# Attention scores of two heads in plain float32, each head in its own 64x64 quarter of TensorE's array

## The chip, the cores and the metric

The kernel runs on the 8 NeuronCores of one Trainium2 chip. Each core computes 128 of the 1024 tokens, and no core talks to another. The metric is the device time of the slowest core in microseconds (us). Engines are TensorE (PE, its weight loads are PEld), VectorE (DVE), ScalarE (ACT), GpSimd (POOL) and SyncE (SP), which issues nearly all DMAs.

## The reference

Two layers: one of attention, one of convolution. Only the attention of the first layer is touched. For 16 heads of 64 dims and three groups of (window, dilation):

```python
WIN_DIL = ((128, 1), (512, 4), (2048, 16))
q = _apply_rope(qkv[:, :, 0], cos, sin)      # t1, t2 = halves of the head's 64 dims
k = _apply_rope(qkv[:, :, 1], cos, sin)      # concat(t1*cos - t2*sin, t2*cos + t1*sin)
for g, (window, dilation) in enumerate(WIN_DIL):
    o_g, lse_g = _dilated_window_attention(q[:, :, g], k[:, :, g], v[:, :, g], dilation, window // dilation)
wts = softmax(stack(lses)); o = sum(wts * stack(outs))      # all in float32
```

A softmax per group, weighted by the groups' sums of exponentials, is one softmax over the keys of all three groups, and that is how the kernel computes it.

## The kernel before

Each core holds a window of 1024 tokens, ordered by residue (token index mod 4), and computes 160 queries: its 128 and the 32 before them, 40 of each residue. Features lie in the partitions. The attention loop goes over 8 pairs of heads (`hp`), 128 feature rows each. A pair has eleven chunks of projections (`CHUNK_LIST`): keys of group 2 in two chunks of 512 columns ("2a", "2b"), its queries (160 columns), keys of group 1 in two chunks of 336, its queries, keys of group 0 (288), its queries, and three chunks of values.

Keys and values are projected in three passes: weights and activations are each split into a high part (float32r, rounded) and a low part (what is left), and the products high x high, low x high and high x low are summed (`three_passes`, lines 145 to 147). ScalarE makes the high part of a weight (L187), GpSimd the low part (L193). Queries are projected in plain float32 (L493), which the trace shows as two records a matmul. Three PSUM banks (`bank_p`) take the chunks in turn: a projection waits until the chunk three places before it was read (`new_chunk`).

VectorE rotates each key and query chunk (`turn`): one multiplication by the cosines (L948, 128 partitions), then the multiplications by the sines into the other half (L951). The weight columns of keys and queries are reordered so that the first halves of both heads' dims fill partitions 0 to 63 and the second halves 64 to 127; a sine multiplication takes 64 partitions, so there are two. For key chunks GpSimd adds the two parts (`rotate`): for groups 0 and 2 in three instructions (high part L893, sum L895, low part L897), for group 1 in one (L899). For query chunks VectorE adds (L961), and writes the queries twice side by side, once with the other head's partitions multiplied by zero and once with its own (L966), in groups 0 and 2 also their low parts (L972).

Scores (`scores`) are made for one residue `s` at a time: 80 rows (2 heads x 40 queries) by 712 keys (288 of group 0, 168 of group 1, 256 of group 2) in `bank_s`. The two heads share all 128 partitions, and the zeros keep them apart. Groups 0 and 2 take three passes, group 1 one plain float32 matmul (L518). Then, for each residue, VectorE adds the masks (L997, L998), takes the maximum (L1000) and makes the bias (L1002), ScalarE takes the exponential with its sum (L767), VectorE divides (L1009), TensorE turns the 80 rows in six transposes (L528, L531) into `bank_t`, ScalarE copies them out with a scale (L779, L787), and TensorE multiplies groups 0 and 1 with the values (`times_v`, L547, L553). These take half the array each: 64 columns of it for each head, both into one bank, `bank_o`. Group 2 is finished after the loop, in `mix` (L633: 64 rows of the array for each half of the keys, two banks) and `third_group` (L650: 64 columns a head).

Every engine runs its instructions in the order written. TensorE's order interleaves two pairs. After the first key chunk of pair `hp` it computes the scores of residue 2 of pair `hp - 1`, after the second chunk those of residue 3; then the other projections, with turns of the previous pair's residues 0 and 1 behind the fourth and the fifth chunk, the first product with the values behind the sixth, the turns of residues 2 and 3 behind the seventh and the eighth, the second product behind the first value chunk, and the pair's own scores of residues 0 and 1 behind the last two value chunks. VectorE's order follows it: after the first chunk's rotation it divides residue 1 and masks residue 2, after the second it divides residue 2 and masks residue 3, then comes the first query chunk. ScalarE takes the exponentials of residues 2 and 3 ahead of the copies of residues 0 and 1. A score waits until the mask addition of the residue before has read `bank_s`; the first product with the values waits until ScalarE has copied residues 0 and 1.

Of the kernel before, what the change touches and what calls it, by code (L numbers as in the profile page):

```python
# [20 lines left out]
F32R = mybir.dt.float32r  # L21
# [6 lines left out]
P = 128  # L28
# [24 lines left out]
NROW = 2 * NQL  # L53
NK0 = RES * L0
# [30 lines left out]
NCONST = 7  # L85
# [37 lines left out]
def f(ap):  # L123
    return ap.bitcast(F32)
# [106 lines left out]
def attention(nc, a, keep):  # L231
# [17 lines left out]
    IN_PART_CHUNKS = [c for c in KEY_CHUNKS if CHUNKS[c][1] != 1]  # L249
    NKHI = len(IN_PART_CHUNKS)  # L250
    QSTEPS = 5
# [5 lines left out]
    with ExitStack() as ctx:  # L257
# [7 lines left out]
        prob = [places[0:NROW, at_prob + s * NKEY:at_prob + (s + 1) * NKEY] for s in range(RES)]  # L265
# [13 lines left out]
        IN_PARTS = (0, 2)  # L279
        keys, queries = {}, {}  # L280
        for g, n in enumerate((NK0, RES * L1, SEQ)):
            for table, name, shape in ((keys, "keys", [P, n]), (queries, "queries", [P, RES, NROW])):
                table[g] = [m.sb(f"{name}{g}_{part}", shape, F32R) for part in ("hi", "lo")] if g in IN_PARTS else m.sb(f"{name}{g}", shape)
# [5 lines left out]
        top = [m.sb(f"top{s}", [NROW, 1]) for s in range(RES)]  # L289
        bias = [m.sb(f"bias{s}", [NROW, 1]) for s in range(RES)]  # L290
        den = [m.sb(f"den{s}", [NROW, 1]) for s in range(RES)]
        rstd = m.sb("rstd", [P, SEQ])
        warm = m.sb("warm", [P, 1])

# [41 lines left out]
        s_khi = m.sem("keys_hi_and_sum")  # L336
        s_qhi = m.sem("queries_hi_and_sum")
# [38 lines left out]

        def qstep(hp, c):
            return QSTEPS * hp + {2: 0, 1: 2, 0: 3}[CHUNKS[c][1]]

# [48 lines left out]
        with nc.Block() as block:  # L428
# [27 lines left out]
            def _(pe):  # L456
# [50 lines left out]
                def scores(hp, s):  # L507
                    n = 4 * hp + s
                    pe.wait_ge(s_rot, NKC * (hp + 1))
                    pe.wait_ge(s_rotq, NG * (hp + 1))  # L510
                    wait(pe, s_mask, n)
                    for g, at, k in ((0, KX0, slice(0, NK0)), (1, KX1, slice(s * L1, (s + 1) * L1)), (2, KX2, slice(s * NL, (s + 1) * NL))):
                        c = S_AT + at
                        out = bank_s[0:NROW, c:c + k.stop - k.start]
                        if g in IN_PARTS:
                            last = three_passes(pe, out, [part[:, s, :] for part in queries[g]], [part[:, k] for part in keys[g]])
                        else:
                            last = pe.matmul(out, queries[g][:, s, :], keys[g][:, k], start=True, stop=True)  # L518
                    last.then_inc(s_sc, 1)

                def transpose(hp, s):
                    at, reader = turn_half(hp, ("p", s))
                    pe.wait_ge(s_norm, 4 * hp + s + 1)
                    pe.wait_ge(*reader)
                    square = keep.ident[0:NROW, 0:NROW]
                    for i in range(NTILE):
                        size = min(P, KX2 - i * P)
                        pe.transpose(bank_t[0:size, at + i * NROW:at + (i + 1) * NROW], prob[s][:, i * P:i * P + size], square)  # L528
                    for t in range(NPAIR):
                        i = NTILE + t  # L530
                        last = pe.transpose(bank_t[:, at + i * NROW:at + (i + 1) * NROW], prob[s][:, KX2 + t * P:KX2 + (t + 1) * P], square)  # L531
# [351 lines left out]
            def _(pool):  # L883
                def rotate(hp, j):
# [6 lines left out]
                    if g in IN_PARTS:  # L891
                        hi, lo = (part[:, to] for part in keys[g])
                        pool.tensor_tensor(hi, cos_part, sin_part, ALU.add).then_inc(s_khi, 1)  # L893
                        pool.wait_ge(s_khi, 2 * NKHI * hp + 2 * IN_PART_CHUNKS.index(c) + 1)
                        pool.tensor_tensor(cos_part, cos_part, sin_part, ALU.add).then_inc(s_khi, 1)  # L895
                        pool.wait_ge(s_khi, 2 * NKHI * hp + 2 * IN_PART_CHUNKS.index(c) + 2)
# [10 lines left out]

                pool.tensor_copy(select.rearrange("p r (g i) -> p r g i", g=4),
# [24 lines left out]
            def _(dve):  # L933
                def turn(hp, c):
# [8 lines left out]
                    else:  # L943
                        cos_part, sin_part = query_part(hp, c), q_turned
                        wait(dve, s_qhi, qstep(hp, c))
# [3 lines left out]
                    for i in range(2):  # L949
                        here, there = slice(HD * i, HD * (i + 1)), slice(HD * (1 - i), HD * (2 - i))  # L950
# [3 lines left out]
                def rotate_queries(hp, c):  # L954
# [3 lines left out]
                    g = CHUNKS[c][1]  # L958
                    n = qstep(hp, c)
                    q_straight = query_part(hp, c)  # L960
                    dve.tensor_tensor(q_straight, q_straight, q_turned, ALU.add).then_inc(s_qhi, 1)  # L961
                    dve.wait_ge(s_qhi, n + 1)
                    for e in range(2):
                        at, mine = slice(e * NQL, (e + 1) * NQL), keep.consts[:, 5 + e:6 + e]
                        to = queries[g][0] if g in IN_PARTS else queries[g]
# [861 lines left out]
```

## Time and profile before

| | us |
|---|---|
| median of 2 runs | 640.63 (640.27 to 641.0) |
| the profiled execution's own time | 640.29 |
| its span on the slowest core (core 5) | 638.5 |
| spans of the 8 cores | 622.5 to 638.5 |
| busy in the span: TensorE, VectorE, ScalarE, GpSimd | 612.8, 391.1, 272.9, 245.5 |

All rows below are of core 5. A matmul's duration in the trace reaches from its start to its result, and several are under way at once, so the speed of a stream is read from the distance of starts. A row of the timeline that merges several instructions ("x16") gives the start of the first and the time to the end of the last. "[1.31 <-X]" at the end of a row is idle time of the engine ahead of it and what ended it.

### The profile page before, as it was taken

The page shows a single profiled execution, that of the slowest core. Times are in us where ns is not written, and L with a number is a line of the kernel's source. Part 1 is how long each engine was busy: PE and PEld are TensorE (multiplying, and loading weights), DVE is VectorE, ACT ScalarE, POOL GpSimd, SP SyncE. Part 2 cuts the span into 40 slices and gives each one's busy share as a digit, 9 for nine tenths or more (in the row PEclk, how much of TensorE's full clock was granted, in tenths as well). Part 3 has the DMA queues.
Part 4 walks back from the last instruction along what each step waited for, and adds up shares of the span by engine and source line. Part 5 has one row for each costly group of instructions (what it writes and reads, how often), then busy time and mean ns, then how long its engine had stood idle before and what let it go on. Part 6 is the DMA issues. An engine that isn't in the chain of part 4 may idle for free. (4 is left out here: it accounts for less than half of the span.)

```text
span 638.5 us, 12220 instructions; the slowest of 8 cores (622.5 to 638.5 us)
## 1 busy us (share of the span) xinstructions
PE 612.8 (96%) x4652; PEld 576.0 (90%) x4652; DVE 391.1 (61%) x928; ACT 272.9 (43%) x683; POOL 245.5 (38%) x245
## 2 busy tenths in 40 slices
PE   2999999999999999999999999999999899999988
PEld 1589999999999999999999989998889898999988
DVE  3766387488488488488488488454551526995332
ACT  5743206406406406406406406247540534885431
POOL 3548245266256256256256256000000102993010
PEclk9999799999999999999999999999999998888878
DMA  8935012312312303303402303264669693767541
GB/s 235 328 110 177 22 41 93 132 33 101 133 31 103 132 28 108 132 26 124 116 22 111 133 16 118 100 191 132 209 211 283 216 257 124 213 195 211 184 138 33
DMA packets 24777, 84.63 MB, mean 133 GB/s; under 512 B 3056, under 2 KB 4752, under 8 KB 24592
## 3 DMA queue, kind: packets, MB, share of 16 engines
q1 hardware_dynamic: 24384, 83.73, 40.9%
q8 instruction: 37, 0.61, 0.4%
q10 hardware_dynamic: 336, 0.13, 0.1%
q14 instruction: 20, 0.16, 0.1%
HBM read 83.33 MB, written 0.52 MB: 131 GB/s over the span
## 5 line engine op out<-in xcount | busy, mean ns | idle before, releaser
L145 PE MATMUL all_bank_p<-layer_h_hi,all_w_hi 128*128 128x336 f32 (+2 forms) x480 | 167.1, 348 | 12.1 <-DVE layer_h_lo L1044 12.1
L146 PE MATMUL all_bank_p<-layer_h_lo,all_w_hi 128*128 128x336 f32 (+2 forms) x480 | 160.8, 335 | 0.0
L147 PE MATMUL all_bank_p<-layer_h_hi,all_w_lo 128*128 128x336 f32 (+2 forms) x480 | 160.7, 335 | 0.0
L193 POOL TENSOR_TENSOR all_w_lo<-all_w_raw,all_w_hi 128x1024 fp32r<-128x1024 f32 x39 | 92.9, 2381 | 115.5 <-ACT all_w_hi L187 115.5
L145 PEld LDWEIGHTS all_bank_p<-layer_h_hi,all_w_hi 128*128 128x128 f32 x480 | 91.4, 190 | 20.4 <-issue 14.1
L147 PEld LDWEIGHTS all_bank_p<-layer_h_hi,all_w_lo 128*128 128x128 f32 x480 | 91.3, 190 | 6.1
L146 PEld LDWEIGHTS all_bank_p<-layer_h_lo,all_w_hi 128*128 128x128 f32 x480 | 91.6, 191 | 5.2
L767 ACT ACTIVATE at_x_or_values_and_prob<-at_x_or_values_and_prob,at_bias 80x712 f32<-80x712 f32 x32 | 28.5, 892 | 144.1 <-DVE at_bias L1002 144.1
L951 DVE TENSOR_TENSOR at_rope_parts_or_mixed<-all_bank_p,all_sin 64x160 f32<-64x160 f32 (+3 forms) x120 | 69.5, 579 | 1.6
L948 DVE TENSOR_TENSOR at_rope_parts_or_mixed<-all_bank_p,all_cos 128x512 f32<-128x512 f32 (+2 forms) x37 | 27.4, 740 | 45.3 <-PE all_bank_p L147 40.1
L493 PE MATMUL all_bank_p<-all_h_queries,all_w_raw 128*128 128x160 f32 x368 | 54.4, 301 | 0.0
L893 POOL TENSOR_TENSOR at_keys_hi<-at_rope_parts_or_mixed 128x512 fp32r<-128x512 f32 (+1 forms) x24 | 26.8, 1119 | 65.2 <-DVE at_rope_parts_or_mixed L951 65.2
L493 PEld LDWEIGHTS all_bank_p<-all_h_queries,all_w_raw 128*128 128x128 f32 x368 | 50.7, 190 | 0.4 <-issue 0.4
L1554 POOL TENSOR_TENSOR ta_acc<-ta_acc,ta_tap 128x128 f32<-128x128 f32 x85 | 35.5, 455 | 37.3 <-ACT ta_tap L1460 37.2
L779 ACT ACTIVATE at_x_or_values_and_prob<-all_bank_t,at_rstd_of_keys 128x80 f32<-128x80 f32 (+1 forms) x128 | 30.9, 323 | 32.8 <-PE all_bank_t L531 32.3
L187 ACT ACTIVATE all_w_hi<-all_w_raw 128x1024 fp32r<-128x1024 f32 x40 | 42.1, 1053 | 3.7 <-PE all_bank_t L147 2.5
L997 DVE TENSOR_TENSOR at_x_or_values_and_prob<-all_bank_s,layer_mask 80x288 f32<-80x288 f32 x32 | 14.5, 454 | 46.7 <-PE all_bank_s L147 46.2
L1543 POOL MEMSET ta_warm<- 128x1 f32 x1 | 0.1, 98 | 97.4 <-POOLq L428 97.4
L1647 DVE SCALAR_TENSOR_TENSOR all_bank_o<-ta_u,all_chan,all_bank_o 128x128 f32<-128x128 f32 x131 | 35.8, 348 | 0.0
L787 ACT ACTIVATE at_deep_prob<-all_bank_t,at_rstd_of_keys 64x20 f32<-64x20 f32 x128 | 34.8, 272 | 1.2
L1009 DVE TENSOR_SCALAR at_x_or_values_and_prob<-at_x_or_values_and_prob,at_den 80x712 f32<-80x712 f32 x32 | 31.9, 996 | 1.1
L1460 ACT ACTIVATE ta_tap<-ta_u,all_chan 128x128 f32<-128x128 f32 x85 | 30.1, 395 | 0.6 <-POOL ta_acc L1554 0.3
(248 smaller groups left out, 1183.7 us busy)
## 6 DMA issues: line engine op xcount, KB each, us to landing
all_w_raw<-w SPq DMA_DIRECT2D x136, 512.0 KB, 4.9
all_w_raw<-xt SPq DMA_DIRECT2D x8, 512.0 KB, 3.6
at_x_or_values_and_prob<-xk SPq DMA_DIRECT2D x5, 512.0 KB, 10.2
ta_pp_weights<-pw SPq DMA_DIRECT2D x1, 1024.0 KB, 9.1
all_h_queries<-xq SPq DMA_DIRECT2D x1, 640.0 KB, 12.0
all_cos<-xk SPq DMA_DIRECT2D x1, 512.0 KB, 12.9
all_sin<-xk SPq DMA_DIRECT2D x1, 512.0 KB, 14.6
at_deep_prob<-xk SPq DMA_DIRECT2D x1, 512.0 KB, 15.3
```

The costliest lines, as they stand in the source:

```text
L145: pe.matmul(out, lhs[0], rhs[0], start=first, stop=False)
L146: pe.matmul(out, lhs[0], rhs[1], start=False, stop=False)
L147: return pe.matmul(out, lhs[1], rhs[0], start=False, stop=last)
L187: act.activation(self.hi[n % NW][:], self.raw[SPLIT[n] % NRAW][:], ACT.Copy).then_inc(self.s_hi, 1)
L193: eng.tensor_tensor(self.lo[n % NW][:], self.raw[SPLIT[n] % NRAW][:], f(self.hi[n % NW][:]), ALU.subtract).then_inc(self.s_lo, 1)
L493: last = pe.matmul(out[:, 0:NQ], w.whole(i, k), keep.hq[:, k, :], start=k == 0, stop=k == KC - 1)
L779: act.activation(probT[0:rows, s % 2, i * NROW:(i + 1) * NROW], bank_t[0:rows, at + i * NROW:at + (i + 1) * NROW], ACT.Copy, scale=rcol[0: ...
L787: last = act.activation(to, source, ACT.Copy, scale=rcol[rows, r:r + 1])
L951: last = dve.tensor_tensor(by_sub_residue(sin_part[there, 0:n], c), by_age(src[here, 0:n], c), sin[here], ALU.mult)
L1009: dve.tensor_scalar(prob[s][:], prob[s][:], den[s][:], None, ALU.mult).then_inc(s_norm, 1)
L1554: pool.tensor_tensor(sums[n % 2][:], sums[n % 2][:], tap[g % len(tap)][:], ALU.add).then_inc(s_padd, 1)
L1647: dve.scalar_tensor_tensor(dst, src, wk, dst, ALU.mult, ALU.add).then_inc(s_dtap, 1)
```

## The change

Keys and queries are kept in plain float32, with each head's 64 dims in their own order: one head in partitions 0 to 63, the other in 64 to 127, and in each the first 32 dims ahead of the last 32. A score of one group is two matmuls, one a head, with 64 rows and 64 columns of the array each; the output has 104 rows: 40 queries of one head in partitions 0 to 39, 24 rows that come from queries set to zero, 40 queries of the other in 64 to 103. The sine multiplications take 32 partitions each, so there are four. GpSimd makes each rotated key chunk in one addition, VectorE each query chunk. The zero masks, `s_khi`, `s_qhi` and the low parts go. Mask tensors, maxima, biases and sums have 104 rows. A transpose of the probabilities multiplies by a 104x104 permutation (`order`, made at the start on GpSimd), so the padding rows come out last and are overwritten by the next transpose.

```diff
+SROW = HD + NQL
-        prob = [places[0:NROW, ...
+        prob = [places[0:SROW, ...
-        IN_PARTS = (0, 2)
...
+            keys[g] = m.sb(f"keys{g}", [P, n])
+            queries[g] = m.sb(f"queries{g}", [P, RES, HD])
+        order = m.sb("rows_in_order", [P, SROW])
 def scores(hp, s):
+                    pe.wait_ge(s_qpad, NG)
+                    heads = [slice(e * HD, (e + 1) * HD) for e in range(2)]
                     for g, at, k in (...):
                         c = S_AT + at
-                        out = bank_s[0:NROW, c:c + k.stop - k.start]
-                        if g in IN_PARTS:
-                            last = three_passes(pe, out, [part[:, s, :] for part in queries[g]], [part[:, k] for part in keys[g]])
-                        else:
-                            last = pe.matmul(out, queries[g][:, s, :], keys[g][:, k], start=True, stop=True)
+                        for row in heads:
+                            last = pe.matmul(bank_s[row, c:c + k.stop - k.start], queries[g][row, s, :], keys[g][row, k], start=True, stop=True)
 def transpose(hp, s):
-                    square = keep.ident[0:NROW, 0:NROW]
+                    square = order[0:SROW, :]
-                        pe.transpose(bank_t[0:size, at + i * NROW:at + (i + 1) * NROW], prob[s][:, i * P:i * P + size], square)
+                        pe.transpose(bank_t[0:size, at + i * NROW:at + i * NROW + SROW], prob[s][:, i * P:i * P + size], square)
 def rotate(hp, j):
-                    if g in IN_PARTS:
-                        hi, lo = (part[:, to] for part in keys[g])
-                        pool.tensor_tensor(hi, cos_part, sin_part, ALU.add).then_inc(s_khi, 1)
-                        pool.tensor_tensor(cos_part, cos_part, sin_part, ALU.add).then_inc(s_khi, 1)
-                        pool.tensor_tensor(lo, cos_part, f(hi), ALU.subtract).then_inc(s_rot, 1)
-                    else:
-                        pool.tensor_tensor(keys[g][:, to], cos_part, sin_part, ALU.add).then_inc(s_rot, 1)
+                    pool.tensor_tensor(keys[g][:, to], cos_part, sin_part, ALU.add).then_inc(s_rot, 1)
+                for g in range(NG):
+                    pool.memset(queries[g][:, :, NQL:], 0.0).then_inc(s_qpad, 1)
+                for at, first, n in ((0, 0, NQL), (NQL, HD, NQL), (2 * NQL, NQL, HD - NQL)):
+                    pool.tensor_copy(order[:, at:at + n], keep.ident[:, first:first + n]).then_inc(s_order, 1)
 def turn(hp, c):
-                    for i in range(2):
-                        here, there = slice(HD * i, HD * (i + 1)), slice(HD * (1 - i), HD * (2 - i))
+                    part = HD // 2
+                    for i in range(4):
+                        here, there = slice(part * i, part * (i + 1)), slice(part * (i ^ 1), part * ((i ^ 1) + 1))
                         last = dve.tensor_tensor(by_sub_residue(sin_part[there, 0:n], c), by_age(src[here, 0:n], c), sin[here], ALU.mult)
 def rotate_queries(hp, c):
-                    dve.tensor_tensor(q_straight, q_straight, q_turned, ALU.add).then_inc(s_qhi, 1)
-                    for e in range(2):
...
-                        last = dve.tensor_scalar(to[:, :, at], like(q_straight, c), mine, None, ALU.mult)
-                    if g in IN_PARTS:
-                        for e in range(2):
...
-                            last = dve.scalar_tensor_tensor(queries[g][1][:, :, at], like(q_straight, c), mine, f(queries[g][0][:, :, at]),
-                                                            ALU.mult, ALU.subtract)
+                    dve.tensor_tensor(queries[CHUNKS[c][1]][:, :, 0:NQL], like_queries(query_part(hp, c)), like_queries(q_turned), ALU.add).then_inc(s_rotq, 1)
```

## Rows read from the trace of the kernel before

**Rows 1.** The page, span in 40 slices of 16 us: TensorE's granted clock in tenths.
```profile
PEclk9999799999999999999999999999999998888878
```

**Rows 2.** Busy time by engine, one stretch of the loop; clock, DMA share, GB/s last.
```profile
154.00:201.00 47.00, 47.00 (x349) 44.29 (x348) 33.03 (x72) 18.28 (x50) 23.02 (x17) 1.00 0.25 83
```

**Rows 3.** Timeline of TensorE, one pair: start us, us, engine line operation.
```profile
177.42 0.29 PE L145 MATMUL all_bank_s<-at_keys_hi,at_queries_hi 128*80 128x288 f32 x1
...
178.45 0.38 PE L504 MATMUL all_bank_t<-all_ident,at_v_turned_in 128*128 128x128 f32 x2
...
195.95 2.38 PE L493 MATMUL all_bank_p<-all_h_queries,all_w_raw 128*128 128x160 f32 x16
198.25 0.50 PE L547 MATMUL all_bank_o<-at_x_or_values_and_prob 128*64 128x80 f32 x8
198.58 0.61 PE L553 MATMUL all_bank_o<-at_x_or_values_and_prob 128*64 128x40 f32 x16
199.13 0.40 PE L145 MATMUL all_bank_p<-layer_h_hi,all_w_hi 128*128 128x288 f32 x1
```

**Rows 4.** Timeline of VectorE, the same pair.
```profile
177.62 1.08 DVE L948 TENSOR_TENSOR at_rope_parts_or_mixed<-all_bank_p,all_cos 128x512 f32<-128x512 f32 x1 [3.15 <-PE all_bank_p L147]
...
182.66 0.45 DVE L997 TENSOR_TENSOR at_x_or_values_and_prob<-all_bank_s,layer_mask 80x288 f32<-80x288 f32 x1
...
185.06 1.06 DVE L948 TENSOR_TENSOR at_rope_parts_or_mixed<-all_bank_p,all_cos 128x512 f32<-128x512 f32 x1
```

**Rows 5.** Timeline of ScalarE, the same pair.
```profile
192.16 0.89 ACT L767 ACTIVATE at_x_or_values_and_prob<-at_x_or_values_and_prob,at_bias 80x712 f32<-80x712 f32 x1 [6.41 <-DVE at_bias L1002]
...
197.00 1.13 ACT L787 ACTIVATE at_deep_prob<-all_bank_t,at_rstd_of_keys 64x20 f32<-64x20 f32 x4
```

**Rows 6.** Timeline of TensorE after the loop: row tiles of `mix`, column tiles of `third_group`.
```profile
437.70 0.30 PE L633 MATMUL all_bank_p<-at_deep_prob,all_w_raw 64*128 64x160 f32 x1
...
437.70 0.30 PE L633 MATMUL all_bank_o<-at_deep_prob,all_w_raw 64*128 64x160 f32 x1
...
437.83 0.30 PE L633 MATMUL all_bank_p<-at_deep_prob,all_w_raw 64*128 64x160 f32 x1
...
441.86 1.31 PE L650 MATMUL all_bank_s<-at_x_or_values_and_prob,all_w_raw 128*64 128x160 f32 x16
```

**Rows 7.** Timeline of TensorE: the six transposes of one residue.
```profile
191.38 0.44 PE L528 MATMUL all_bank_t<-all_ident,at_x_or_values_and_prob 80*128 80x80 f32 x4
191.66 0.30 PE L531 MATMUL all_bank_t<-all_ident,at_x_or_values_and_prob 80*128 80x80 f32 x2
```

**Rows 8.** Groups of VectorE by line and shape: busy us, mean ns of one | idle before.
```profile
L951 DVE TENSOR_TENSOR at_rope_parts_or_mixed<-all_bank_p,all_sin 64x512 f32<-64x512 f32 x32 | 34.1, 1067 | 0.4
...
L951 DVE TENSOR_TENSOR at_rope_parts_or_mixed<-all_bank_p,all_sin 64x160 f32<-64x160 f32 x46 | 14.8, 322 | 0.6
...
L951 DVE TENSOR_TENSOR at_rope_parts_or_mixed<-all_bank_p,all_sin 64x336 f32<-64x336 f32 x28 | 14.1, 505 | 0.4
...
L961 DVE TENSOR_TENSOR all_bank_p<-all_bank_p,at_rope_parts_or_mixed 128x160 f32<-128x160 f32 x23 | 7.6, 332 | 0.8
```

**Rows 9.** Timelines and the mask tensors' rows, start of the program and first pair.
```profile
9.51 0.69 POOL L913 TENSOR_SCALAR all_h_queries<-at_x_or_values_and_prob,all_chan 128x160 f32<-128x160 f32 x1 [7.24 <-DMA at_x_or_values_and_prob<-xk]
...
L442 SPq DMA_DIRECT2D layer_mask<-mask x2: 423/1955/3487, 12.8 to 16.3; - x2
...
DMA to landing us min/median/max: 16.2/17.6/19.0
...
57.88 0.67 DVE L972 SCALAR_TENSOR_TENSOR at_queries_lo<-all_bank_p,all_consts,at_queries_hi 128x160 fp32r<-128x160 f32 x2
...
61.93 0.29 PE L145 MATMUL all_bank_s<-at_keys_hi,at_queries_hi 128*80 128x288 f32 x1
```

**Rows 10.** Timelines after the last pair: ScalarE and TensorE.
```profile
422.97 0.89 ACT L767 ACTIVATE at_x_or_values_and_prob<-at_x_or_values_and_prob,at_bias 80x712 f32<-80x712 f32 x1 [4.22 <-DVE at_bias L1002]
...
429.80 0.50 PE L547 MATMUL all_bank_o<-at_x_or_values_and_prob 128*64 128x80 f32 x8 [1.31 <-issue]
```

More of the change, by code:

```diff
@@ L84 @@
 NCHAN = DWW + TAPS
-NCONST = 7
+NCONST = 5
 K2, Q2, K1, Q1, K0, Q0, V0, V1 = range(8)
@@ L264, in attention @@
         at_prob, at_probT = NVT * P, NVT * P + RES * NKEY
-        prob = [places[0:NROW, at_prob + s * NKEY:at_prob + (s + 1) * NKEY] for s in range(RES)]
+        prob = [places[0:SROW, at_prob + s * NKEY:at_prob + (s + 1) * NKEY] for s in range(RES)]
         probT = places[:, at_probT:at_probT + 2 * PTW].rearrange("p (t n) -> p t n", t=2)
@@ L288, in attention @@
         zsil = m.sb("silu_z", [P, HPAIRS, NQ])
-        top = [m.sb(f"top{s}", [NROW, 1]) for s in range(RES)]
-        bias = [m.sb(f"bias{s}", [NROW, 1]) for s in range(RES)]
-        den = [m.sb(f"den{s}", [NROW, 1]) for s in range(RES)]
+        top = [m.sb(f"top{s}", [SROW, 1]) for s in range(RES)]
+        bias = [m.sb(f"bias{s}", [SROW, 1]) for s in range(RES)]
+        den = [m.sb(f"den{s}", [SROW, 1]) for s in range(RES)]
         rstd = m.sb("rstd", [P, SEQ])
         warm = m.sb("warm", [P, 1])
+        order = m.sb("rows_in_order", [P, SROW])
         v_all = m.sb("v_turned_in", [P, NK0 + 2 * NOWN])
@@ L335, in attention @@
         s_rot = m.sem("keys_rotated")
[L336 to L337 removed]
+        s_qpad = m.sem("queries_padded")
+        s_order = m.sem("rows_in_order")
         s_rotq = m.sem("queries_rotated")
@@ L944, in turn @@
                         cos_part, sin_part = query_part(hp, c), q_turned
-                        wait(dve, s_qhi, qstep(hp, c))
+                        wait(dve, s_rotq, NG * hp + NG - 1 - CHUNKS[c][1])
                     cos, sin = (by_age(t[:, SETS[CHUNKS[c][0]][0]:][:, 0:n], c) if CHUNKS[c][1] == 2 and c in KEY_CHUNKS else chosen(t[:], c)
@@ L957, in rotate_queries @@
                     wait(dve, s_sc, 4 * hp)
-                    g = CHUNKS[c][1]
-                    n = qstep(hp, c)
-                    q_straight = query_part(hp, c)
-                    dve.tensor_tensor(q_straight, q_straight, q_turned, ALU.add).then_inc(s_qhi, 1)
-                    dve.wait_ge(s_qhi, n + 1)
-                    for e in range(2):
-                        at, mine = slice(e * NQL, (e + 1) * NQL), keep.consts[:, 5 + e:6 + e]
-                        to = queries[g][0] if g in IN_PARTS else queries[g]
-                        last = dve.tensor_scalar(to[:, :, at], like(q_straight, c), mine, None, ALU.mult)
-                    if g in IN_PARTS:
-                        last.then_inc(s_qhi, 1)
-                        dve.wait_ge(s_qhi, n + 2)
-                        for e in range(2):
-                            at, mine = slice(e * NQL, (e + 1) * NQL), keep.consts[:, 5 + e:6 + e]
-                            last = dve.scalar_tensor_tensor(queries[g][1][:, :, at], like(q_straight, c), mine, f(queries[g][0][:, :, at]),
-                                                            ALU.mult, ALU.subtract)
-                    last.then_inc(s_rotq, 1)
+                    dve.tensor_tensor(queries[CHUNKS[c][1]][:, :, 0:NQL], like_queries(query_part(hp, c)), like_queries(q_turned), ALU.add).then_inc(s_rotq, 1)
                 def norm_z(hp):
@@ L1730, in mask @@
         ok = (d >= 0) & (d <= reach) & (d % dilation == 0) & (tk + start >= 0)[None, :]
-        return np.tile(np.where(ok, np.float32(0), np.float32(NEG)), (2, 1))
+        one = np.where(ok, np.float32(0), np.float32(NEG))
+        return np.concatenate([one, np.zeros((HD - NQL, len(tk)), np.float32), one])
     return (np.concatenate([mask(own[AT0:], shift, 1, 128) for shift in range(RES - 1, -RES, -1)], axis=1),
@@ L1741, in constants @@
     c[:, 0] = np.float32(1.0) / (np.float32(THETA) ** (2 * (part % 32) / HD).astype(np.float32))
-    c[:, 1] = np.where(np.arange(P) < HD, 1.0, -1.0)
-    c[:, 5] = part < 32
-    c[:, 6] = part >= 32
+    c[:, 1] = np.where(part < HD // 2, 1.0, -1.0)
     c[:, 2] = 0.0 if core == 0 else 1.0
@@ L1762, in weight_stream @@
                 col = (kind * NG + g) * DM + hp * P
-                order = np.arange(P) if kind == 2 else halves_first
-                blocks[PER_HP * hp + which[g]] = block(wi[:, col:col + P][:, order], 0)
+                blocks[PER_HP * hp + which[g]] = block(wi, col)
         blocks[W_ZA + hp] = block(wi, 3 * NG * DM + hp * P)
```

22 lines of the change are left out of this document (7 added, 15 removed).

## The prediction

> **What bounds the kernel now.** I read the slices of the page first: TensorE is granted nine tenths of its clock or more from the sixth slice to the thirty-third, so a stretch of the attention loop can be read without thinking of the clock [rows 1]. Then the busy times of one stretch of that loop: TensorE is busy for all of its 47.00 us, VectorE for 33.03, ScalarE for 18.28, GpSimd for 23.02, at a granted clock of 1.00 [rows 2]. TensorE is the bound of the loop, so each nanosecond that the change adds to its stream is paid in full. Whether VectorE's load matters is not a matter of its 70%, but of the point at which TensorE waits for something that VectorE started. So I followed one head pair in the timelines, from the end of its first key projection on.
>
> There are two paths from that point. TensorE's own: scores of residue 2 at 177.42, then projections, residue 3 and two turns of probabilities, and a query projection of sixteen records from 195.95. Records of that width follow each other every 0.136 us (worked out below), so it is through at 195.95 + 16 x 0.136 = 198.13, and the first product with the values begins at 198.25 [rows 3]. The other goes through VectorE and ScalarE: VectorE rotates the first key chunk from 177.62, masks residue 2 from 182.66, rotates the second key chunk from 185.06 [rows 4], masks residue 3; ScalarE, which waited for that bias, takes its exponential at 192.16, and then without a pause copies turned probabilities, makes a weight's high part and copies again, until 197.00 + 1.13 = 198.13 [rows 5]. The product with the values needs both. They arrive together: VectorE's chain has no slack at all, though VectorE is idle a third of the time.
>
> **The change part by part.**
>
> *Scores on TensorE.* Today a score (three groups, keys and queries of groups 0 and 2 in three passes) goes from 177.42 to the next turn at 178.45: 1.03 us [rows 3]. After it there are six plain float32 matmuls of 64x64, which run as two records each, twelve in all: two heads x (288 + 168 + 256 = 712 columns) x two records. No quarter runs in this trace; the nearest rows are tiles of half the array. In the mixing stage two row tiles start in the same hundredth (437.70 and 437.70) and the next pair 0.13 later; in the third group two column tiles share a bank, and sixteen records of 160 columns take 1.31 to the end of the last [rows 6], where one after the other they would need twice the 8 x 0.136. I read a pair as 0.136 for 160 columns (the 0.13 shown, with the step to its partner), 0.85 ns a column. So with the two heads side by side a score streams 2 x 712 x 0.85 ns = 1.21 us. Changing the shape of the tiles costs something: the sixteen half-array records from 198.58 to the full-array matmul at 199.13 take 0.55 [rows 3], and eight pairs of 40 columns stream in 0.27, so 0.28 is not streaming. I take 0.30 for going to quarters and back, with 0 and 0.60 as ends. A score becomes 1.51, **0.48 more** (0.18 to 0.78).
>
> A rule speaks against the side-by-side reading. The rows show row tiles only with a bank each, and a shared bank only between column tiles [rows 6]; the two heads of a score are in different rows and write one bank, in different partitions. The Trainium skill (TensorEngine Tiling (Array Packing), Restrictions and Gotchas) says that different row tiles can't access one PSUM bank at the same time. By the rows the score adds 0.48; by that rule it would be the second case below.
>
> *Turning the probabilities.* Six transposes each, moving 104 columns instead of 80. Four take 191.66 - 191.38 = 0.28 [rows 7], 0.070 each; at 104/80 of that, 0.021 more, so **0.12 more** a residue.
>
> *Rotation on VectorE.* Each chunk's sine part goes from two instructions of 64 partitions to four of 32. A multiplication of 128 partitions x 512 takes 1.08 [rows 4], one of 64 x 512 takes 1.067 [rows 8]: the partitions don't matter, so I take 1.067 for 32 as well; the fourth case prices half of it. A chunk of 512 gains 2 x 1.067 = 2.13, one of 336 2 x 0.505, one of 160 2 x 0.322 [rows 8]; the 288 one lies between, about 0.45. A pair: 2 x 2.13 + 2 x 1.01 + 0.9 + 3 x 0.64 = **9.1 more**. Out go thirteen query instructions (sum, two halves by masks, low parts), of about the addition's 0.332 [rows 8]; three additions stay: **3.3 to 3.8 less**. Net some 5.5 a pair, and VectorE still fits in the stretch (33 + 5.5 of more than 47). But the order decides: both 512 chunks, +4.27, lie ahead of residue 3's bias, and all the query work that goes lies behind it. None of the saving reaches the chain.
>
> *GpSimd.* A key chunk of groups 0 and 2 needs one addition, not three instructions. GpSimd is on neither path (23.02 busy of 47, [rows 2]); nothing is gained. In exchange, the high part's addition right behind each rotation stays, so what VectorE's next operation meets there stays too.
>
> *Set-up.* Three small fills and three copies on GpSimd lie ahead of its first wait for x, which lasts 7.24 us [rows 9]: hidden; uncovered, six of at most the 0.69 of the first operation there would be 4. The masks have 104 rows instead of 80, 30% of two DMAs; the second is issued at 16.3 and lands at most 19.0 later, at 35.3 [rows 9], and the first use is after 61.93. SP's queue behind them holds weight loads for the next pair; nothing on it waits longer by more than a fraction of a microsecond. In the first pair VectorE finishes its rotations at 57.88 + 0.67 = 58.55 and TensorE starts its first score at 61.93 [rows 9]. From 43 us on VectorE works there without a break: +2.13 (second 512 chunk), +2.0, +0.9, +1.9, less 3.5, gives 62.0: a wait of about 0.2.
>
> **Sum for a pair.** VectorE's chain is 4.27 longer, TensorE's path up to the product with the values 2 x 0.48 + 2 x 0.12 = 1.20. The longer one sets it: the product starts 4.27 later, and TensorE waits 3.1 in all. Where it first stops: residue 3's scores need residue 2's mask read, which comes 2.13 later, at about 185.8, while TensorE is there at 184.75, so 1.0; next the fourth-to-last projection waits for the first query chunk, about 0.3; the rest at the product, for ScalarE. Behind that point nothing else is late: VectorE is through with the pair's rotations 14.9 after the bias, near 211.3, and the next pair's first score would start near 217.9. Then come two more turns and two more scores of the pair, 0.24 + 0.96. **5.47 a pair.** Seven pairs have this overlap: 38.3. The first pair: two scores and the wait, 1.2. The last has no rotations beside it; its product already waits 1.31 [rows 10], following residue 3's exponential at 422.97, so two scores shift it by 0.96 and later turns by 0.24: 1.2. Together 40.7. The profiled execution took 640.29 (span 638.5), the median shown is 640.63, so the two agree within 0.1%: 640.3 + 40.7 = **681**. The tail, with its eight tenths of clock [rows 1], runs the same instructions and is taken as unchanged. About 2% (13 us) is what a measurement of this kernel can tell from no change.
>
> **The rivals.**
>
> *Forecast*: heads side by side, VectorE's chain sets the pair. Its own range: 18 exposed scores x 0.30 = 5.4 either way, some 3 for the waits: 673 to 690.
>
> *Second: the heads don't overlap.* Then a score streams 2.42 + 0.30 = 2.72, 1.69 more. TensorE's path to the product is then 3.38 + 0.24 = 3.62 longer, still under 4.27, so the chain hides half of it: 4.27 + 0.24 + 3.38 = 7.89 a pair, 55.2 for seven, 3.6 and 3.6 at the ends: 62.4, so 703. For it: no row with two row tiles in one bank. Against it: column tiles do share one. The Trainium skill's rule on row tiles and banks, told above, would make it this case.
>
> *Third: TensorE's terms alone.* If VectorE's order had slack that I have not seen (for instance an earlier start of the chain once TensorE is slower), only 32 x (0.48 + 0.12) = 19.2 is left: 659. Against it: the two arrivals at 198.13 [rows 3, 5].
>
> *Fourth: not slower.* The mechanism is the price of a 32-partition multiplication. If time went by partitions as well as columns, four would cost what two do now, and the chain would stay as it is. It decides from below (2 x 1.067 + 0.60) / 4 = 0.68 us each for 512 columns. TensorE's terms are then all, and at their lower end, 32 x (0.18 + 0.12) = 9.6, the time is 650, within 2%. Against it: 1.08 at 128 partitions, 1.067 at 64 [rows 4, 8].
>
> *Fifth: the waits cost clock.* In the fifth slice the clock is down to seven tenths [rows 1]: 0.3 x 16 = 4.8 us lost. Once in each of seven pairs that would be 34 more, 715. Against it: a wait of 1.31 [rows 10] in a stretch whose slices show full clock, and none of mine is over 1.8 in one piece.
>
> **How the numbers follow.** Forecast 0.55, second 0.20, third 0.12, fifth 0.07, fourth 0.05, anything else 0.01. The range reaches from the third to the second case, 660 to 704, and leaves out the fourth and the fifth. Slower by over 2% (above 653) is all but the fourth: 0.94; within 2% 0.05; faster 0.01.
>
> **What would show it.** In the changed profile: the two heads' records in the same hundredth, and a score of 1.5 (2.7 for the second rival); sine multiplications twice as many at 1.07 for 512 columns; TensorE waiting for VectorE's mask ahead of residue 3's scores and for ScalarE's copies ahead of the first product with the values, 3 us a pair; the time from one pair's first product to the next pair's 5.5 longer; the tail's stages as long as now. I am wrong if the sine multiplications are cheaper, if the granted clock falls inside the loop, or if the heads follow each other.

## The result, and the profile after

The kernel before takes 640.01 us (median of 10 runs, 639.18 to 641.0), the changed kernel 679.04 (median of 13, 667.76 to 736.08). The ratio of the compared runs is **1.0449 [1.0435, 1.0463]**: slower by 28.7 us of 640.0, where 40.7 were forecast. The comparison leaves disturbed runs out, and here that keeps, of the changed kernel, runs whose cores all held their clock to the end (667.8 to 670.2), while four cores of the kernel before did not in its profiled execution, and its other runs took the same time within 1.2 us.

The profiled execution of the changed kernel took 679.39. The mean granted clock tells its cores apart, as it does before the change. Cores of both kernels, changed kernel first:

```profile
core 2: 677.3 us, clock 0.967
...
core 5: 664.4 us, clock 0.997
```
```profile
core 0: 625.9 us, clock 0.992
...
core 5: 638.5 us, clock 0.962
core 6: 622.5 us, clock 0.997
```

The mean of the two cores near 0.967 after is 677.4 and of the four near 0.96 before 638.0; of the six above 0.99 after it is 664.8, of the four above 0.99 before 624.8. At like clocks the kernels are 39.5 and 40.0 apart. Core 5 of the changed kernel is read from here on, as core 5 was before.

The same 47 us of the loop, by engine (span, TensorE, its weight loads, VectorE, ScalarE, GpSimd, clock, DMA share, GB/s):

```profile
154.00:201.00 47.00, 44.23 (x328) 38.06 (x328) 32.53 (x71) 18.27 (x50) 15.70 (x9) 1.00 0.19 69
```

TensorE was busy for all of it [rows 2] and now stands idle for 2.8. VectorE's busy time in the stretch has hardly moved, 33.03 to 32.53, but the stretch now holds less of a pair: over the whole execution core 5's went from 391.1 to 437.9, which is 5.8 a pair (5.5 forecast). GpSimd's has fallen by a third. No busy share tells that this is the slower kernel. The timeline of TensorE does, one pair of it (start, us):

```profile
188.61 1.42 PE L514 MATMUL all_bank_s<-at_keys,at_queries 64*64 64x288 f32 x12
189.96 0.44 PE L500 MATMUL all_bank_t<-all_ident,at_v_turned_in 128*128 128x128 f32 x2
...
197.01 1.42 PE L514 MATMUL all_bank_s<-at_keys,at_queries 64*64 64x288 f32 x12 [1.01 <-DVE at_x_or_values_and_prob L978]
...
204.50 0.52 PE L527 MATMUL all_bank_t<-at_rows_in_order,at_x_or_values_and_prob 104*128 104x104 f32 x4
204.85 0.34 PE L530 MATMUL all_bank_t<-at_rows_in_order,at_x_or_values_and_prob 104*128 104x104 f32 x2
...
210.16 2.44 PE L489 MATMUL all_bank_p<-all_h_queries,all_w_raw 128*128 128x160 f32 x16 [0.72 <-DVE at_queries L954]
213.83 0.50 PE L546 MATMUL all_bank_o<-at_x_or_values_and_prob 128*64 128x80 f32 x8 [1.24 <-issue]
214.13 0.64 PE L552 MATMUL all_bank_o<-at_x_or_values_and_prob 128*64 128x40 f32 x16
...
267.30 0.50 PE L546 MATMUL all_bank_o<-at_x_or_values_and_prob 128*64 128x80 f32 x8 [1.24 <-issue]
```

Against [rows 3]: a score takes 189.96 - 188.61 = 1.35 to the next turn, where it took 1.03. There are three waits where there was none, 1.01 for the mask of residue 2, 0.72 for the queries, 1.24 at the first product with the values. From one pair's first product to the next it is 267.30 - 213.83 = 53.47; before it was 47.98. The waits over the whole loop (total us, count, the longest; one of the eight at the product is the last pair's, which waited before the change too):

```profile
PE all_bank_o L546 <- issue: 10.0, 8, 1.5
PE all_bank_s L514 <- DVE at_x_or_values_and_prob L978: 7.0, 7, 1.0
PE all_bank_p L489 <- DVE at_queries L954: 3.8, 7, 0.7
```

VectorE and ScalarE, answering to [rows 4, 5]:

```profile
188.72 1.06 DVE L943 TENSOR_TENSOR at_rope_parts_or_mixed<-all_bank_p,all_cos 128x512 f32<-128x512 f32 x1 [3.28 <-PE all_bank_p L149]
189.79 4.33 DVE L947 TENSOR_TENSOR at_rope_parts_or_mixed<-all_bank_p,all_sin 32x512 f32<-32x512 f32 x4
...
195.91 0.46 DVE L977 TENSOR_TENSOR at_x_or_values_and_prob<-all_bank_s,layer_mask 104x288 f32<-104x288 f32 x1
...
199.56 4.34 DVE L947 TENSOR_TENSOR at_rope_parts_or_mixed<-all_bank_p,all_sin 32x512 f32<-32x512 f32 x4
```
```profile
207.79 0.89 ACT L766 ACTIVATE at_x_or_values_and_prob<-at_x_or_values_and_prob,at_bias 104x712 f32<-104x712 f32 x1 [8.79 <-DVE at_bias L982]
...
212.61 1.13 ACT L786 ACTIVATE at_deep_prob<-all_bank_t,at_rstd_of_keys 64x20 f32<-64x20 f32 x4
```

ScalarE's last copy ends at 212.61 + 1.13 = 213.74, and the product starts at 213.83: that is the wait that the profile puts down to "issue". From VectorE's first rotation of the pair to the exponential of residue 3 it was 192.16 - 177.62 = 14.54; now it is 207.79 - 188.72 = 19.07, 4.53 more. This pair is the longest of core 5's seven; the next one is like the others, 261.26 - 242.39 = 18.87, 4.33 more:

```profile
242.39 1.06 DVE L943 TENSOR_TENSOR at_rope_parts_or_mixed<-all_bank_p,all_cos 128x512 f32<-128x512 f32 x1 [3.28 <-PE all_bank_p L149]
```
```profile
261.26 0.89 ACT L766 ACTIVATE at_x_or_values_and_prob<-at_x_or_values_and_prob,at_bias 104x712 f32<-104x712 f32 x1 [8.59 <-DVE at_bias L982]
```

The start of the last stage shows where the rest of the forecast went. Its first matmul, on core 5 before, and on cores 5 and 2 after:

```profile
511.24 0.43 PE L1341 MATMUL all_bank_p<-ta_squares,all_ones 128*128 128x160 f32 x2
```
```profile
550.85 0.43 PE L1321 MATMUL all_bank_p<-ta_squares,all_ones 128*128 128x160 f32 x2
```
```profile
551.91 0.43 PE L1321 MATMUL all_bank_p<-ta_squares,all_ones 128*128 128x160 f32 x2
```

Up to there core 5 has lost 39.6 us. From there to the end of the span it took 127.3 before (638.5 - 511.24) and takes 113.6 after (664.4 - 550.85); core 2 after takes 125.4. The clock of stretches inside that stage, core 5 before, then core 5 after:

```profile
540.00:580.00 40.00, 40.00 (x260) 40.00 (x260) 38.54 (x151) 35.71 (x105) 36.24 (x88) 0.82 0.72 213
```
```profile
580.00:620.00 40.00, 37.16 (x288) 36.41 (x287) 37.92 (x148) 34.69 (x104) 35.74 (x86) 1.00 0.76 234
```

The same instructions run there, at 0.82 of the clock or at all of it, and that is worth 12 to 14 us (125.4 and 127.3 against 113.6). The slices of the page don't show the difference between the kernels [rows 1], as each page is of the slowest core, and both of these cores lost their clock at the end:

```profile
PEclk9999799999999999999999999999999999888878
```

### The profile page after: what moved, and what is told of

Read it like the earlier page. It is cut to its first block and busy times, and to the rows that moved or that the text cites. A ratio compares the mean times of both kernels' runs of the same rounds, so it can differ in the third digit from the quotient of the medians.

```text
span 677.6 us, 12513 instructions; the slowest of 8 cores (663.4 to 677.6 us)
## 1 busy us (share of the span) xinstructions
PE 632.9 (93%) x4780; PEld 567.4 (84%) x4780; DVE 437.0 (64%) x976; ACT 273.1 (40%) x683; POOL 187.3 (28%) x203
## 5 line engine op out<-in xcount | busy, mean ns | idle before, releaser
L947 DVE TENSOR_TENSOR at_rope_parts_or_mixed<-all_bank_p,all_sin 32x160 f32<-32x160 f32 (+3 forms) x240 | 138.8, 578 | 3.2
L766 ACT ACTIVATE at_x_or_values_and_prob<-at_x_or_values_and_prob,at_bias 104x712 f32<-104x712 f32 x32 | 28.5, 891 | 177.8 <-DVE at_bias L982 177.8
L890 POOL TENSOR_TENSOR at_keys<-at_rope_parts_or_mixed 128x512 f32<-128x512 f32 (+2 forms) x40 | 41.4, 1036 | 131.2 <-DVE at_rope_parts_or_mixed L947 131.2
L514 PE MATMUL all_bank_s<-at_keys,at_queries 64*64 64x168 f32 (+2 forms) x384 | 45.4, 368 | 7.1 <-DVE at_x_or_values_and_prob L978 7.1
L977 DVE TENSOR_TENSOR at_x_or_values_and_prob<-all_bank_s,layer_mask 104x288 f32<-104x288 f32 x32 | 14.6, 458 | 50.6 <-PE all_bank_s L514 50.2
L514 PEld LDWEIGHTS all_bank_s<-at_keys,at_queries 64*64 64x64 f32 x384 | 24.7, 132 | 22.4 <-issue 16.1
L989 DVE TENSOR_SCALAR at_x_or_values_and_prob<-at_x_or_values_and_prob,at_den 104x712 f32<-104x712 f32 x32 | 31.9, 997 | 1.1
```

The costliest lines, as they stand in the source:

```text
L514: last = pe.matmul(bank_s[row, c:c + k.stop - k.start], queries[g][row, s, :], keys[g][row, k], start=True, stop=True)
L947: last = dve.tensor_tensor(by_sub_residue(sin_part[there, 0:n], c), by_age(src[here, 0:n], c), sin[here], ALU.mult)
```

## The experiments

The theory: VectorE's chain sets the pair, lengthened by the sine multiplications ahead of residue 3's mask, and TensorE's own terms add 2.4 a pair under it. The rivals are those of the prediction. "Distance" below is the time from one pair's first product with the values to the next pair's on one core; before it is 47.98. The first four ran on one chip (before: 635.84, 7 runs, 627.71 to 642.66), the other four on another (before: 639.96, 11 runs).

**1. The kernel before with four sine multiplications.**
```diff
-                    for i in range(2):
-                        here, there = slice(HD * i, HD * (i + 1)), slice(HD * (1 - i), HD * (2 - i))
+                    part = HD // 2
+                    for i in range(4):
+                        here, there = slice(part * i, part * (i + 1)), slice(part * (i ^ 2), part * ((i ^ 2) + 1))
```


> The kernel before with its full-array three-pass scores, and only the sine multiplications split: four of 32 partitions instead of two of 64, the same values. Theory: VectorE's chain sets the pair. Both 512 chunks lie ahead of residue 3's bias, so 4 x 1.07 = 4.3 us more, and TensorE's own path is unchanged: the distance from one pair's first product with the values to the next pair's goes from 47.98 to about 52.2, with some 4 us of waits a pair. Rival (the quarters' own cost makes the waits): the distance stays at 48, since no quarter is in it. On the tail's clock: if waits in the loop keep the tail at full clock, the time is about 657 and the granted clock over 0.99 on all cores; if the tail is clocked as in the kernel before, about 670 with four cores at 0.96.

676.6 us (4 runs), ratio 1.0657 [1.0564, 1.0751], more than either time that was expected. First products of three pairs on core 0, and the loop's waits:

```profile
111.02 0.80 PE L547 MATMUL all_bank_o<-at_x_or_values_and_prob 128*64 128x80 f32 x8
...
163.79 0.50 PE L547 MATMUL all_bank_o<-at_x_or_values_and_prob 128*64 128x80 f32 x8
...
217.88 0.50 PE L547 MATMUL all_bank_o<-at_x_or_values_and_prob 128*64 128x80 f32 x8
```
```profile
PE all_bank_p L493 <- DVE at_queries_lo L973: 17.3, 7, 2.5
PE all_bank_s L145 <- DVE at_x_or_values_and_prob L999: 10.8, 7, 1.5
```

Without a single quarter the pair is 52.8 long, then 54.1. The two waits sum to 4.0 a pair: the chain alone does it, and the idle time of TensorE is the chain's 4.27, nearly. The part of 54.1 that is beyond the expected 52.2 is for the most part clock. The second wait is 2.5 us in one piece, up to 213.83 in the third of these pairs, and right behind it the granted clock falls, as it does in five of the seven pairs of this core:

```profile
212.00:216.00 4.00, 2.17 (x9) 2.17 (x10) 3.83 (x11) 3.85 (x14) 1.96 (x1) 0.77 0.00 0
```

It is 0.81 in the next 4 us: 0.23 x 4 + 0.19 x 4 = 1.7 us lost, and 54.1 less that is 52.4. That is the fifth rival, in a kernel that the prediction was not about.

**2. The quarters alone.** The changed kernel with two sine multiplications of 64 partitions, which leaves the sine part with the wrong partner dims.
```diff
-                    part = HD // 2
-                    for i in range(4):
-                        here, there = slice(part * i, part * (i + 1)), slice(part * (i ^ 1), part * ((i ^ 1) + 1))
+                    for i in range(2):
+                        here, there = slice(HD * i, HD * (i + 1)), slice(HD * (1 - i), HD * (2 - i))
```


> The changed kernel with two sine multiplications of 64 partitions instead of four of 32. It computes the sine part with the wrong partner dims; every other operation is that of the changed kernel. Theory: without the longer chain only TensorE's terms are left, 0.32 (as the changed profile shows for a score, 1.35 instead of 1.03) + 0.12 a residue, 1.76 a pair: the distance between first products 49.8, TensorE waiting for nothing in the loop. Rival (quarters make the waits): 53 as in the changed kernel. Tail's clock: if it is the waits that keep it up, the tail falls to 0.81 here as in the kernel before, about 654; if it is the quarters, full clock and about 641.

647.99 (4 runs), ratio 1.0236 [1.0159, 1.0313]; no wait of TensorE is left in the loop. Core 5:

```profile
152.04 0.50 PE L546 MATMUL all_bank_o<-at_x_or_values_and_prob 128*64 128x80 f32 x8
...
202.36 0.50 PE L546 MATMUL all_bank_o<-at_x_or_values_and_prob 128*64 128x80 f32 x8
```

The distance is 50.32, 2.34 more than before. The expected 49.8, from the visible 1.35 of a score, missed; the prediction's terms of TensorE, 4 x (0.48 + 0.12) = 2.40, are closer. Of the 7 us above the 641 that were expected at full clock, the distance makes 4 (8 x 0.52); one of 16 pairs of cores had the lower clock at the end.

**3. The changed kernel with the masks ahead of other work on VectorE.** Nothing is left out; normalisations go behind both masks.
```diff
-                        normalise(hp - 1, 1)
                         mask_and_max(hp - 1, 2)
...
-                            normalise(hp - 1, 2)
                             mask_and_max(hp - 1, 3)
                             v_read(hp - 1, 4)
+                            normalise(hp - 1, 1)
...
+                            normalise(hp - 1, 2)
                             normalise(hp - 1, 3)
```


> The changed kernel with VectorE's order altered: residue 2's mask right behind the first key chunk, residue 3's right behind the second, and the divisions of residues 1 and 2 behind them. The same work and the same values. Theory: residue 2's mask is read before TensorE needs it, residue 3's bias comes about 3.5 us earlier, so nearly all of the 3 us of waits go: distance between first products 50 to 50.4 instead of 53.5, some 22 us off the changed kernel. Rival (VectorE is simply overloaded beside the quarters): the waits move elsewhere and the distance stays over 53. Tail's clock: at full clock about 644, at the clock of the kernel before about 656.

649.38 (4 runs), ratio 1.0262 [1.0178, 1.0347], between the two expected times; two of 16 pairs of cores had the lower clock at the end. Core 5:

```profile
203.23 0.50 PE L546 MATMUL all_bank_o<-at_x_or_values_and_prob 128*64 128x80 f32 x8
...
253.55 0.50 PE L546 MATMUL all_bank_o<-at_x_or_values_and_prob 128*64 128x80 f32 x8
```

With all of VectorE's work in place, only in another order, the distance is the 50.32 of experiment 2 and the three waits are gone, as expected. So it is what stands ahead of the masks in VectorE's order that costs 53.47 - 50.32 = 3.15 a pair, 22 us over seven pairs, and not VectorE's load.

**4. The heads one after the other.**
```diff
-                    for g, at, k in (...):
-                        c = S_AT + at
-                        for row in heads:
+                    for row in heads:
+                        for g, at, k in (...):
+                            c = S_AT + at
```


> The changed kernel with the two loops of a score exchanged: the three matmuls of one head, then the three of the other, instead of the heads alternating. If two quarters run side by side only when neighbours in the order are of different heads, the six records of a head follow each other, a score takes 2.5 to 2.7 us instead of 1.35, and since half of that lies behind VectorE's chain the distance grows from 53.5 by 2.4 to 2.7: 18 us more in all. If TensorE takes records of the other head ahead, 1.35 and no change.

705.19 (685.46 to 718.16, 6 runs). The times lie too far apart for an interval, so the trace alone is used. Core 5:

```profile
194.48 1.96 PE L514 MATMUL all_bank_s<-at_keys,at_queries 64*64 64x288 f32 x12
196.37 0.44 PE L500 MATMUL all_bank_t<-all_ident,at_v_turned_in 128*128 128x128 f32 x2
...
219.66 0.50 PE L546 MATMUL all_bank_o<-at_x_or_values_and_prob 128*64 128x80 f32 x8 [1.24 <-issue]
...
274.14 0.50 PE L546 MATMUL all_bank_o<-at_x_or_values_and_prob 128*64 128x80 f32 x8 [1.24 <-issue]
```

A score takes 1.89 against 1.35, so in the order that was tested the heads do overlap; had they run one after the other in both, the order could not matter. Neither expectation met the size: the second head starts 0.54 after the first, and from there the two run side by side. The distance grew by 54.48 - 53.47 = 1.0 only, though four scores are 2.2 longer: the wait for the mask shrank to 3.2 in all (7.0 in the changed kernel). Half of what TensorE spends more is hidden behind VectorE's chain, as the prediction had it for its second rival.

**5. The changed kernel again, without an edit, on the second chip.**

> The changed kernel as it is, beside the kernel before on one chip, for the granted clock of the tail. In the profiles so far the kernel before had four cores at 0.81 from 540 us on and 12 us more than the other four; the changed kernel mostly none. If the change itself keeps the tail's clock up, the kernel before has such cores in most runs here and this one in few, and the difference of the times is 28 to 31 us. If it was the chip's or the run's chance, both have them equally often and the difference is 38 to 41 us.

678.91 (7 runs, 668.82 to 679.22) against 639.96 (11 runs, 638.48 to 641.21), ratio 1.0541 [1.046, 1.0622], with waits of 10.1, 7.1 and 3.8 and a distance of 53.5. The loop repeats to a tenth of a microsecond. The clock of the last stage is what differs between runs. Cores lose it in pairs (0 and 1, 2 and 3, and so on). On this chip every run of the kernel before had such a pair (cores 6 and 7 in 11 of 11, cores 0 and 1 in none); one of the seven runs of the changed kernel had none, and took 668.82. The other six took 676.9 to 679.2. The medians are 39.0 apart, the 38 to 41 of the second expectation. At like clock it is the same: the median core is 39.7 us longer among those with a mean clock above 0.985 (665.0 and 625.3), and 39.5 among those between 0.955 and 0.975 (676.4 and 636.9).

**6. Experiment 3 again, beside it.**

> The changed kernel with residue 2's and 3's masks ahead on VectorE, once more, for the tail's clock and the size of its gain. The distance between first products was 50.32 here and 53.47 in the changed kernel, so 7 x 3.15 = 22 us faster than the changed kernel at the same clock, and 2.34 x 8 = 16 to 19 slower than the kernel before. Tail: if waits in the loop matter for its clock, it is lower here more often than in the changed kernel; if the quarters do, the same as there.

660.46 (8 runs, 658.02 to 738.93), ratio 1.0314 [1.0292, 1.0336]; distance 50.32 again. The medians of 5 and 6 differ by 18.5, where 7 x 3.15 = 22 were expected; at like clock the median cores differ by 21.5 (643.5 here) and 21.2 (655.2 here). It stays slower than the kernel before, by 18 at like clock: 2.34 a pair is TensorE's, and this order doesn't hide it. For the tail's clock the first of the two expectations came nearer: pairs of cores had the lower clock in 21 of 32 cases here and in 13 of 28 in experiment 5, a small difference of few runs.

**7. Every score matmul twice, on top of 3.**
```diff
-                        for row in heads:
+                        for row in heads * 2:
```


> The kernel with the masks first, and every score matmul made twice (the same values, written twice), with no more changes of the tile shape. If a pair of records streams at 0.85 ns a column, a score grows from 1.35 by 2 x 712 x 0.85 = 1.21 to 2.56, and the rest, what enters and leaves the quarters, doesn't grow: 4.8 a pair, distance from 50.3 to about 55.2. If what I take for the change of shape is a cost of each matmul, it doubles too, and the distance goes to 56.4 or more.

695.91 (2 runs), ratio 1.0875 [1.0848, 1.0902]. Core 5:

```profile
216.77 0.50 PE L546 MATMUL all_bank_o<-at_x_or_values_and_prob 128*64 128x80 f32 x8
...
271.73 0.50 PE L546 MATMUL all_bank_o<-at_x_or_values_and_prob 128*64 128x80 f32 x8
```

The distance is 54.96, 4.64 more, so a second score costs 1.16 (expected: 1.21). That is what a score streams. The whole cost of quarters is 2.34 a pair; less 4 x 0.105 for the transposes, 0.48 a score. So a score takes 1.03 + 0.48 = 1.51, and 1.51 - 1.16 = 0.35 is spent once a score, whether its matmuls are made once or twice. That this is the going to quarters and back is concluded from the difference; no row shows it by itself.

**8. Four sine multiplications only for the two chunks of 512.** The changed kernel; the other chunks get two of 64 partitions, with the wrong partner dims.
```diff
-                    part = HD // 2
-                    for i in range(4):
+                    part = HD // 2 if n == HALF else HD
+                    for i in range(P // part):
```


> The changed kernel with four sine multiplications for the two 512 chunks alone; the other chunks take two of 64 partitions, with the wrong partner dims there. Theory: the two 512 chunks lie ahead of residue 3's bias and set the waits, so the distance stays at 53.4 to 53.5, though 4.8 us of VectorE's work a pair are gone. Rival (VectorE's load as a whole): about half the waits go, 51.8.

709.14 (2 runs, 683.14 and 735.14, too far apart for an interval). Core 0:

```profile
105.57 0.50 PE L546 MATMUL all_bank_o<-at_x_or_values_and_prob 128*64 128x80 f32 x8 [2.18 <-issue]
...
158.93 0.50 PE L546 MATMUL all_bank_o<-at_x_or_values_and_prob 128*64 128x80 f32 x8 [1.89 <-issue]
...
212.37 0.50 PE L546 MATMUL all_bank_o<-at_x_or_values_and_prob 128*64 128x80 f32 x8 [1.90 <-issue]
...
267.20 0.50 PE L546 MATMUL all_bank_o<-at_x_or_values_and_prob 128*64 128x80 f32 x8 [1.89 <-issue]
```

The distance is 53.36 and 53.44, as expected: the two chunks ahead of residue 3's mask make all of it, and 4.8 us less work for VectorE behind the mask gives nothing. What no theory expected comes next, 54.83, with the clock of the 4 us behind the third of these products:

```profile
213.00:217.00 4.00, 4.00 (x28) 3.94 (x25) 0.10 (x1) 0.35 (x1) 3.74 (x3) 0.57 0.45 177
```

With the wait for queries gone, the idle time stands in one piece of 1.9 ahead of the small products, and the clock drops behind it, in four of the seven pairs of this core.

## Why the prediction was right, and where it was wrong

- *A score on quarters, +0.48 (1.21 streaming, 0.30 for the shape).* Right: 0.48, from 1.16 and 0.35 (experiments 2 and 7). The visible 1.35 is short of 1.51 because the rest lies outside the score's own records: 0.09 more ahead of them (from the last projection record to the first of the score 0.32, before 0.23), and 0.06 more behind (from the turn to the next projection 0.20, before 0.14).
- *The heads side by side.* Right. In the trace of the changed kernel the records of the two heads start 0.006 to 0.007 us apart, in one bank and in different partitions, and a score takes 1.35. The Trainium skill, TensorEngine Tiling (Array Packing), Restrictions and Gotchas, says that different row tiles can't access one PSUM bank at the same time; by that rule a score would have been the second rival's 2.72, and the trace doesn't agree.
- *Transposes, +0.12 a residue.* Four take 204.85 - 204.50 = 0.35, 0.0875 each against 0.070 [rows 7]: +0.105.
- *Sine multiplications of 32 partitions at 1.067.* Right, 64 of them:
```profile
L947 DVE TENSOR_TENSOR at_rope_parts_or_mixed<-all_bank_p,all_sin 32x512 f32<-32x512 f32 x64 | 68.5, 1070 | 0.9
```
  The fourth rival needed 0.68.
- *The chain +4.27, the pair +5.47, TensorE waiting 3.1 of it.* The chain is 4.33 longer in most pairs, and from the product to the next pair's rotation it is 242.39 - 213.83 = 28.56, where it was 27.35 (225.60 - 198.25), 1.21 more for the 1.20 of two turns and two scores; the pair is 5.49 longer (53.47 - 47.98). The waits are 1.0, 0.5 and 1.3 in the mean, 2.8 in all. The mask's was forecast right (1.0), but more of the rest stands at the queries (0.3 was forecast) and less at the product. The third rival falls by experiment 3: without the chain's part the distance is 50.32, not 53.47. The fifth falls for this kernel (clock 1.00 in its stretch), though it occurs in experiments 1 and 8.
- *The ends, 1.2 and 1.2, and 40.7 in all.* The start of the last stage came 39.6 us later on core 5, and 39.6 to 41.6 later on the eight cores, 40.7 in the mean. So up to there the sum was right. Its start was less so: the sum's own figures for the first pair give no wait to speak of (62.0 against 61.93) and not 0.2, while core 5's first score came 0.76 later, at 62.69, after a wait of 0.83 for GpSimd's low part of a weight that was not forecast. What makes core 5 one of the lowest is clock: in the stretch from 40 to 80 us it was granted 0.96 after the change and 0.91 before, and from its first score to its first product it took 44.24, 3.95 more than before. Core 2, with 0.92 and 0.91 there, took 45.52, 5.27 more. The last pair's product still waits for ScalarE, 1.07 where it was 1.31 [rows 10]:
```profile
469.23 0.50 PE L546 MATMUL all_bank_o<-at_x_or_values_and_prob 128*64 128x80 f32 x8 [1.07 <-issue]
```
- **The step that failed: "The tail, with its eight tenths of clock [rows 1], runs the same instructions and is taken as unchanged."** It runs the same instructions, but its eight tenths are no fixed property of the kernel. A core that has them takes 125 to 127 us from the start of the last stage to its end, a core that doesn't takes 113.6 to 115.3, before and after the change alike. Before the change, core 6 went from this matmul to 622.5, in 113.6 us, with a mean clock of 0.997:
```profile
508.88 0.43 PE L1341 MATMUL all_bank_p<-ta_squares,all_ones 128*128 128x160 f32 x2
```
  The time is that of the slowest core, so one pair of cores with the lower clock is enough. Before the change the profiled execution has two such pairs, and of the changed kernel the runs in the ratio have none, so 40.7 became 28.7; where both sides have them, as in most runs of experiment 5, 678.9 - 640.0 = 38.9 stand. The 28.7 still lies inside the stated range, but that is luck: nothing in the sum allowed for a change of the tail.

Whether the change makes the lower clock rarer stays open. On the second chip pairs of cores had it (both with a mean clock under 0.985) in 30 of 44 cases before the change, in 13 of 28 after it, and in 21 of 32 with the quarters but without the waits (experiment 6). On the first chip it was 12 of 28 before, where one run had none (627.71), and 3 of 32 with the quarters but without the waits (experiments 2 and 3). So the quarters alone don't prevent it on the second chip, and the two chips differ. TensorE's waits alone don't prevent it either: experiment 1, with longer ones, had it on cores 4 and 5.

## What to carry to other kernels

Work that is added to an engine costs what it delays, not what it adds to a busy share: find the point where the bounding engine waits for a product of that engine, and count what stands ahead of it in its queue. Here 4.27 us a pair ahead of a mask cost 3.1, another 4.8 behind it nothing, and two normalisations moved behind the masks gave 21 us back. Where cores differ in granted clock, compare cores at like clock, stage by stage, before a gain or a loss is put down to the change.

## What the runs showed of the hardware that was not expected

- The clock of the last stage goes down on pairs of neighbouring cores, to 0.81 or 0.82, from run to run, with the same program; it was worth 10 to 14 us in 127.
- Idle time of TensorE of 1.9 us (experiment 8) and 2.5 us (experiment 1) in one piece was in most pairs followed by a drop of the clock; 0.57 over 4 us, between the levels of 1.2 and 2.4 GHz, is 0.43 x 4 = 1.7 us lost, and that pair was 1.4 us longer than the one before it. The changed kernel waits 3 us a pair in pieces of 1.0, 0.7 and 1.24 and its clock stays at 1.00 there. Whether the length of the piece or the small products behind it decide was not told apart.
- Quarters of the array overlap even when all of one head's matmuls are issued ahead of the other's (1.89, experiment 4), but less than in alternation (1.35).
